# Differential heads with 128 queries of one sub-head to a score product, and both sub-heads joined before the turn

## The diff under test

The score tile of a differential head now has 128 queries of one sub-head on its partitions: two chunks of the prompt in one product, and 64 queries of the sample for both sub-heads side by side. Sub-head 0 contracts over the array's rows 0 to 63 and sub-head 1 over rows 64 to 127, into different banks, straight from `qk`; `qz` and its clearing are gone. The masked part of a prompt tile is filled through the bias. The memory units of layer 0 take the products on a quarter of the array that layer 1 used already. Once both sums are there, GpSimd scales the second sub-head's weights by -lam/sum in place, VectorE scales the first and adds the second (`join`), and three of the five turns are plain transposes; the sample's two turns still take the matrix. VectorE joins unit i+1 after the maxima of unit i+2, and the turn of unit i+1 waits for that.

```diff
 
+SQUARE = [(0, 0, 0, 0, 128), (1, 0, 128, 128, 256), (0, 1, 0, 384, 128), (1, 1, 128, 512, 256), (2, 1, 384, 768, 192)]
+SHARE = 96
+
+
 def attention_units(layer):
...
 
-            heads.append(dict(kind="diff", tile=t, q=[t] * 5, segs=CHUNKED,
-                              turn=[(0, 0, 0), (128, 1, 64), (256, 2, 128), (384, 2, 256),
-                                    (512, 3, 192), (640, 3, 320), (768, 4, 384), (896, 4, 448)]))
+            heads.append(dict(kind="diff", tile=t, q=[t] * 5, segs=SQUARE,
+                              turn=[(0, 0, 0), (128, 0, 128), (256, 0, 256), (768, 1, 384), (896, 1, 448)]))
             continue
...
             memt = sb("memt", [P, KD, N_MEM], F32, region)
-        with ExitStack() as region:
-            sb("under", [P, 4 * 640], F32, region)
-        qz = sb("qz", [P, 8, 5, P])
+        sb("under", [P, 8 * R])
+        bias_s = sb("bias_s", [P, H_A, 192])
+        sb("above", [P, 8 * R - H_A * 192])
 
...
                     pair = banks[2 * (i % 2):2 * (i % 2) + 2]
+                    if unit["kind"] == "diff":
+                        square_scores(unit["tile"], pair, i, u)
+                        return
                     last_of = {seg[1]: n for n, seg in enumerate(unit["segs"])}
...
                         first = n == 0 or unit["segs"][n - 1][1] != b
-                        qt, out = unit["q"][n], pair[b][:, at:at + keys]
-                        stationary = qz[:, qt, c, :]
+                        qt = unit["q"][n]
                         fox = unit["kind"] == "fox"
...
                         t = unit["tile"]
-                        if layer:
-
-                            for h in range(2):
-                                own = slice(HD * h, HD * h + HD)
-                                q = qk[own, qt, 64 * c:64 * c + 64]
-                                if fox:
-                                    keyed = [(kbT[own, t, 0:keys], 0)] if c < 4 else [
-                                        (ckT[own, t, :], 0), (kbT[own, t, ROWS_P:R], PAST)]
-                                elif unit["kind"] == "mem":
-                                    keyed = [(kmT[own, layer, t - 6, :], 0)]
-                                else:
-                                    keyed = [(cmk[own, qt - 6, :], 0)]
-                                for k, to in keyed:
-                                    last = mm(pair[b][own, at + to:at + to + k.shape[-1]], q, k, start=not fox,
-                                              stop=not fox or last_of[b] == n and to == keyed[-1][1])
-                        elif unit["kind"] == "mem":
-                            last = mm(out, stationary, kmT[:, layer, t - 6, :], start=True, stop=True)
-                        elif unit["kind"] == "mem_s":
-                            last = mm(out, stationary, cmk[:, qt - 6, :], start=True, stop=True)
-                        else:
-                            k = qk[:, 6 + t, :]
-                            if c < 4:
-                                last = mm(out, stationary, k[:, 0:keys], start=True, stop=True)
+                        for h in range(2):
+                            own = slice(HD * h, HD * h + HD)
+                            q = qk[own, qt if layer else qt + 6, 64 * c:64 * c + 64]
+                            if fox:
+                                keyed = [(kbT[own, t, 0:keys], 0)] if c < 4 else [
+                                    (ckT[own, t, :], 0), (kbT[own, t, ROWS_P:R], PAST)]
+                            elif unit["kind"] == "mem":
+                                keyed = [(kmT[own, layer, t - 6, :], 0)]
                             else:
-                                mm(out[:, 0:PAST], stationary, ckT[:, t, :], start=True, stop=True)
-                                last = mm(out[:, PAST:keys], stationary, k[:, ROWS_P:R], start=True, stop=True)
+                                keyed = [(cmk[own, qt - 6, :], 0)]
+                            for k, to in keyed:
+                                last = mm(pair[b][own, at + to:at + to + k.shape[-1]], q, k, start=not fox,
+                                          stop=not fox or last_of[b] == n and to == keyed[-1][1])
                         if last_of[b] == n:
+                            last.then_inc(s_ready, 1)
+
+                def square_scores(t, pair, i, u):
+
+                    if i >= 2:
+                        pe.wait_ge(s_taken, 2 * (u - 2) + 2)
+                    own = [slice(0, HD), slice(HD, P)]
+                    for at, rows, keys in ((0, slice(0, P), P), (P, slice(P, 2 * P), 2 * P)):
+                        for h in range(2):
+                            mm(pair[h][:, at:at + keys], qk[own[h], t, rows], qk[own[h], 6 + t, 0:keys],
+                               start=True, stop=True)
+                    sample = slice(ROWS_P, R)
+                    for b, at, keyed in ((0, 384, lambda o: ckT[o, t, 0:SHARE]), (1, 384, lambda o: ckT[o, t, SHARE:PAST]),
+                                         (1, 384 + PAST - SHARE, lambda o: qk[o, 6 + t, sample])):
+                        for o in own:
+                            k = keyed(o)
+                            last = mm(pair[b][o, at:at + k.shape[-1]], qk[o, t, sample], k, start=True, stop=True)
+                        if at != 384 or b == 0:
                             last.then_inc(s_ready, 1)
...
                             if diff:
-                                pe.wait_ge(w_ready, 2 * u + 1)
+                                pe.wait_ge(w_joined, u + 1)
                             else:
...
                                 pe.wait_ge(pt_second, u)
-                        if n == half:
-                            if diff:
-                                pe.wait_ge(w_ready, 2 * u + 2)
-                            else:
-                                pe.wait_ge(w_second, u - 5)
+                        if n == half and not diff:
+                            pe.wait_ge(w_second, u - 5)
                         rows = ew[u % 3][:, at:at + P]
-                        if diff:
-                            last = mm(aux[to // 256][:, to % 256:to % 256 + HD], rows, dg[:, u % 2, b, :],
+                        if diff and b == 1:
+                            if n == 3:
+                                pe.wait_ge(w_ready, u + 1)
+                            last = mm(aux[to // 256][:, to % 256:to % 256 + HD], rows, dg[:, u % 2, :],
                                       start=True, stop=True)
+                        elif diff:
+                            last = nc.tensor.transpose(aux[to // 256][:, to % 256:to % 256 + P], rows, ident[:])
                         else:
...
 
-            def query_blocks(src, t, g, scale, used=aux_free):
-
-                for e in range(2):
-                    half = slice(HD * e, HD * e + HD)
-                    last = stt(out=qz[half, t, :, HD * e:HD * e + HD],
-                               in0=src[half, :].rearrange("p (c r) -> p c r", c=5), scalar=g[half, :],
-                               in1=scale[half, 0:R].rearrange("p (c r) -> p c r", c=5), op0=ALU.mult, op1=ALU.mult)
-                last.then_inc(used, 1)
-
             def take_slot(f, dst, n, at, w):
...
 
-            def query_tile(f, src, t, name):
+            def query_tile(f, t, name):
                 dve.wait_ge(aux_ready, f + 1)
-                query_blocks(src, t, hgain(name), aux[f % 2])
+                query_scale(t, name, aux[f % 2], aux_free)
 
...
                         low = 192 - 64 * (c if c < 4 else 2)
-                        if unit["kind"] == "diff":
-                            add = bias8[:, unit["tile"], low:low + keys]
+                        out, scores = ew[u % 3][:, to:to + keys], banks[2 * (i % 2) + b][:, at:min(at + keys, 512)]
+                        if unit["kind"] == "diff" and c == 2:
+                            add = bias_s[:, unit["tile"], :].rearrange("p (b k) -> p b k", b=2)
+                            out = out.rearrange("p (b k) -> p b k", b=2)
+                            scores = pairs[i % 2][:].rearrange("p (b k) -> p b k", b=2)[:, :, at:at + SHARE]
+                        elif unit["kind"] == "diff":
+                            add = bias8[:, unit["tile"], 128 - 128 * c:128 - 128 * c + keys]
                         elif unit["kind"] == "fox":
...
                         last = nc.vector.tensor_tensor_reduce(
-                            out=ew[u % 3][:, to:to + keys], in0=banks[2 * (i % 2) + b][:, at:at + keys], in1=add,
+                            out=out, in0=scores, in1=add,
                             scale=-SCALE, scalar=-NEG, op0=ALU.add, op1=ALU.min, accum_out=nb[:, u % 2, n:n + 1])
...
 
+                def join(i):
+
+                    if i >= len(units) or units[i]["kind"] != "diff":
+                        return
+                    u = u0 + i
+                    dve.wait_ge(second_scaled, u + 1)
+                    for n, at, w in ((0, 0, P), (1, P, 2 * P)):
```

(64 more changed lines are left out.)

## What the kernel has to compute

```python
def core(qp, qb):
    visible = (kpos[None, :] // CHUNK) <= (qp[:, None] // CHUNK)
    bias = jnp.where(visible[None], rel_bias(qp, kpos, rel_table), NEG_INF)
    s = jnp.einsum('bqhcd,bkhcd->bchqk', qb, k_all).astype(f32) * SCALE + bias
    pm = jax.nn.softmax(s, axis=-1)
    w = pm[:, 0] - lam * pm[:, 1]
    return jnp.einsum('bhqk,bkhe->bqhe', w.astype(v_all.dtype), v_all)
```

## Baseline

| | before |
|---|---|
| time, median of 3 runs | 1270.56 us (1270.54 to 1270.71) |
| the profiled execution | 1270.87 us, span 1269.0 us |
| PE busy | 1259.1 us (99%) |
| PE weight loads (PEld) | 1241.4 us (98%) |
| DVE (VectorE) busy | 753.9 us (59%) |
| ACT (ScalarE) busy | 561.3 us (44%) |
| POOL (GpSimd) busy | 187.3 us (15%) |
| granted TensorE clock, mean | 1.0 of full speed |
| chain that ended last | PE 97%, ACT 1%, DVE 1% |

### Profiler output for the unedited kernel

How to read it: one execution, slowest core, us unless ns; L and a number is a source line. 1 busy time by engine, 2 the same in 40 slices (tenths; PEclk the granted TensorE clock), 3 DMA queues, 4 the chain that set the end, 5 groups by cost and what they waited for, 6 DMA issues and landing times.

```text
span 1269.0 us, 22398 instructions
## 1 busy us (share of the span) xinstructions
PE 1259.1 (99%) x8772; PEld 1241.4 (98%) x8772; DVE 753.9 (59%) x1135; ACT 561.3 (44%) x829; POOL 187.3 (15%) x206
## 2 busy tenths in 40 slices
PE   9999999999999999999999999999999999999999
PEld 8999999999998999999999999999997899999999
DVE  7766575555677656564555775554456765656433
ACT  6543453344276543433353443333355754343322
POOL 0120021146143000000122000001134420000000
PEclk9999999999999999999999999999999999999999
DMA  8364445643204443454443534354440134443343
GB/s 307 135 180 137 166 145 169 212 173 133 100 35 147 148 166 132 165 171 142 146 170 119 198 133 158 140 166 161 157 167 34 68 133 166 136 162 138 131 141 128
DMA packets 38829, 187.64 MB, mean 148 GB/s; under 512 B 4432, under 2 KB 13008, under 8 KB 23664
## 3 DMA queue, kind: packets, MB, share of 16 engines
q1 hardware_dynamic: 37296, 183.43, 41.7%
q0 software_dynamic: 1184, 3.13, 1.2%
q10 hardware_dynamic: 288, 0.24, 0.1%
HBM read 179.89 MB, written 6.90 MB: 147 GB/s over the span
## 4 chain that ended last, share of the span: by engine, by line
PE 97%; ACT 1%; DVE 1%; DMA 0%; issue 0%; SPq 0%; DVEq 0%; ACTq 0%
PE bank L504 30%; PE bank L506 30%; PE bank L505 30%; PE bank L918 1%; PE bank L780 1%; PE bank L741 1%; PE bank L783 1%; PE bank L750 1%; DMA raw<-in_w_ffn_in 0%; PE outs L530 0%; ACT ew L1321 0%; PE outs L532 0%; PE bank L552 0%; PE outs L817 0%; PE bank L545 0%
## 5 line engine op out<-in xcount | busy, mean ns | idle before, releaser
L504 PE MATMUL bank<-xhi,whi 128*128 128x320 f32 (+1 forms) x1760 | 545.8, 310 | 1.2 <-DVE wlo L1949 1.2
L506 PE MATMUL bank<-xhi,wlo 128*128 128x320 f32 (+1 forms) x1760 | 543.0, 309 | 0.0
L505 PE MATMUL bank<-xlo,whi 128*128 128x320 f32 (+1 forms) x1760 | 543.0, 309 | 0.0
L1562 DVE TENSOR_TENSOR wlo<-raw,whi 128x2048 fp32r<-128x2048 f32 (+1 forms) x176 | 361.5, 2054 | 235.7 <-ACT whi L1155 235.6
L1155 ACT ACTIVATE whi<-raw 128x2048 fp32r<-128x2048 f32 (+1 forms) x177 | 304.4, 1720 | 330.7 <-PE bank L506 325.0
L504 PEld LDWEIGHTS bank<-xhi,whi 128*128 128x128 f32 x1760 | 330.6, 188 | 3.7 <-issue 1.8
L505 PEld LDWEIGHTS bank<-xlo,whi 128*128 128x128 f32 x1760 | 330.7, 188 | 0.5
L506 PEld LDWEIGHTS bank<-xhi,wlo 128*128 128x128 f32 x1760 | 330.6, 188 | 0.0
L504 PE MATMUL bank<-hhi,whi 128*128 128x320 f32 x704 | 217.8, 309 | 0.0
L506 PE MATMUL bank<-hhi,wlo 128*128 128x320 f32 x704 | 217.5, 309 | 0.0
L505 PE MATMUL bank<-hlo,whi 128*128 128x320 f32 x704 | 217.5, 309 | 0.0
(11 more groups left out here) (236 smaller groups left out, 1051.7 us busy)
## 6 DMA issues: line engine op xcount, KB each, us to landing
raw<-in_w_ffn_in SPq DMA_DIRECT2D x85, 1024.0 KB, 4.8
raw<-in_w_ffn_out SPq DMA_DIRECT2D x64, 704.0 KB, 4.1
raw<-in_w_in_a SPq DMA_DIRECT2D x10, 1024.0 KB, 4.7
raw<-in_w_out SPq DMA_DIRECT2D x8, 1024.0 KB, 4.8
raw<-in_w_kv SPq DMA_DIRECT2D x6, 1024.0 KB, 4.7
raw<-in_w_mkv SPq DMA_DIRECT2D x4, 1024.0 KB, 4.8
raw<-in_w_in_b SPq DMA_DIRECT2D x4, 1024.0 KB, 4.8
raw<-in_w_ffn_in SPq DMA_DIRECT2D x6, 256.0 KB, 6.5
```

Source lines behind the costliest of these rows:

```text
L504: mm(acc, wh, mhi(ks[q]), start=start and q == 0, stop=False)
L505: mm(acc, wh, mlo(ks[q]), start=False, stop=False)
L506: last = mm(acc, wl, mhi(ks[q]), start=False, stop=stop and q == nk - 1)
L1562: tt(wlo[slot][:, 0:size], raw[slot][:, 0:size], f32(whi[slot][:, 0:size]), ALU.subtract).then_inc(lo_ready[slot], 1)
```

## On the chip

The kernel needs nearly the same time, 0.22% more.

The changed kernel took 1273.38 us (1271.99 to 1274.80), the one before 1270.70 us beside it. The ratio is 1.0022, with an interval of 1.0014 to 1.0030: 0.22% slower. The profiled execution took 1274.16 us, with a span of 1272.3 us against 1269.0 before, at a mean granted clock of 0.997 against 1.0.

The account below looks back on a forecast made before the run. TensorE was taken to set the pace in layer 0's six differential heads; of a 5.5 us ceiling, a new 4.8 us circle left six times 0.1 to 0.4 us, less about 0.5: 1 us net, 1269.5 us, between 1265.5 and 1274.

Parts of the forecast that it names:

- TensorE saves 0.9 us a head, 5.5 us in all: Layer 0's six differential heads: shorter turns save 0.65 us, scores fall from 1.7 to about 1.4 us.
- the price of a pair: Scores on half the rows: a pair costs about one full product, read from layer 1's 3.9 against 3.8 us.
- 5.5 us over six: that is the ceiling: Six differential heads of layer 0: the most that TensorE's shorter turns and scores could save, 0.9 us a head.
- TensorE's 5.20 of 5.20 us: Two neighbouring stretches at the differential heads: TensorE busy throughout, taken as the sign that it sets the pace.
- a circle through VectorE: Differential heads: turns wait for the join behind the next head's maxima; 4.8 us from turn to turn, against 4.9 before.
- GpSimd's 384 columns: Scaling of the second sub-head in the circle: about 1.0 us, from 505 ns for 192 columns and 399 for 128.
- The two joins: VectorE's last work in the circle before the handover to the turn: about 0.55 us.
- The named way to a slower kernel: GpSimd's scaling takes 1.7 us, not 1.0: circle 5.5 us, kernel near 1274 us; chance of slower overall 0.27.
- six times 0.1 to 0.4 us gained, about 0.5 us lost: Net over six differential heads: small gain each, part given back by memory-query root and split halves; 1 us in all.
- 4.9 us before: A head's time in the old kernel, from a 26.4 us stretch with six turns and five of everything else.

## Looking back

### Why the prediction was wrong

The forecast was 1269.5 us, 1 us faster; the kernel takes 1273.38 us, 0.22% slower than before.

**The main cause.** The two sub-heads are joined by a detour, GpSimd's scaling and VectorE's join. The next turn waits for it, and it holds VectorE's queue, which the program works off in order and in which the copy of the next turned weights stands. With the scaling alone left out the kernel took 1270.2 us, 3.2 us less and level with the kernel before; with the join left out too it took 1267.9 us. That the turn's own wait is not all of it was shown when TensorE waited for neither the join nor the scaling, but both were still done: the kernel took 1273.7 us, as slow as the change. The second and the fourth head then took 3.37 and 3.86 us, as short as without the work, so there the wait had been the limit. The head with the root of the memory queries, though, took 9.15 us against 5.32 without the work: TensorE waited 3.34 us instead of 1.10 for VectorE's copy and then ran at half clock. When the join was put earlier, so that VectorE stood 6.1 us for GpSimd instead of 1.8, the kernel took 1276.2 us; a lower clock, in all four executions, is a part of that. How the 3.2 us of the scaling divide among VectorE's standing, operations that lengthen each other and the clock, no run separates.

**That TensorE saves 0.9 us a head, 5.5 us in all, held, and was rather more.** The turn fell from 1.79 to 0.87 us up to the scores, the scores from 1.62 to 1.40 us, although the price of a pair had been read from products on a quarter of the array, not on half of its rows. But "5.5 us over six: that is the ceiling" was too high. With no scaling and no join at all the kernel gained 2.6 us, because TensorE then waited 1.2 and 0.8 us for copies of ScalarE and 1.1 us for the copy of VectorE behind the root. Before, TensorE's 5.20 of 5.20 us hid how little VectorE and ScalarE were ahead of it.

**That a circle through VectorE appears held** (turn, scores, maxima, scaling, join, next turn), **and its size for a plain head was nearly right**: 4.8 us were forecast, 5.04 us measured. GpSimd's 384 columns took 0.98 us (forecast 1.0). The two joins took 0.79 us where 0.55 was forecast; that is the term of this sum that was too small. The named way to a slower kernel, GpSimd needing 1.7 us for the scaling, is therefore not what happened; that the time came out near its 1274 us is chance.

**The step that failed is "six times 0.1 to 0.4 us gained, about 0.5 us lost".** It set the 4.8 us of a plain head against 4.9 us before, but those were a mean over five turns, the heads with extra work among them. The plain second head had taken 4.48 us, so a circle of 4.8 us was already 0.3 us slower there, and at 5.04 us it is 0.56 us slower. And it gave all extra work of VectorE half a microsecond together, although VectorE had been busy for 5.02 of 5.20 us in the stretch with the root, which left little room for a join of 0.55 us. From turn to turn the heads took 5.70, 5.04, 7.25, 5.65 and 4.85 us, against 5.33, 4.48, 5.33, 5.16 and 4.30 before: each one is longer, together 3.9 us, where 0.1 to 0.4 us less apiece had been forecast. Of the 1.9 us in the third, which holds the root of the memory queries, 0.84 us are the half clock of the profiled execution, and so are 0.61 us in the fourth, which without them would be no longer than before; both figures are estimates from the time at which the join was done and from the length of a turn at either clock. With the root cut to one column the kernel took 1271.7 us, 1.6 us less; the root stood in the kernel before as well, hidden behind TensorE. In the first head VectorE's late maxima made ScalarE's exponentials late, and its copy, the broadcast and the query scaling came behind these. In the fifth GpSimd was still at its subtraction when the reciprocal was there, and VectorE stood 1.38 us.

**What the prediction left out** is that VectorE's and GpSimd's operations lengthen each other. One operation of the root took 1.16 us beside GpSimd's subtraction and 0.48 us before, and the join of 256 columns ahead of the first turn took 1.08 us beside another such subtraction, against 0.48 us without one. The Trainium skill, page "SBUF — State Buffer", section "SBUF: two separate sides", says that a VectorE operation with two SBUF inputs and a GpSimd operation that reads SBUF share a pair of ports, which the one that starts first keeps for its whole instruction. By that rule VectorE's operation, begun 0.04 us after GpSimd's, would wait for the rest of its 0.86 us and need 1.30 us, an estimate; the trace has 1.16 us, so it agrees in the main. It does not agree everywhere: a join of 128 columns, begun 0.05 us after GpSimd's multiplication of 64 columns, took 0.40 us against 0.35 us with GpSimd idle, where the rule would add nearly 0.4 us.

**It also left out the clock.** TensorE's granted clock was 1.0 in every execution before. After the change it was 0.997 in four of eleven timed executions, which took 1273.62 to 1274.80 us; the six at 1.000 took 1271.99 to 1274.54 us, with a median of 1273.0, and one at 0.999 took 1272.64 us. In the profiled one the products ran at half speed (1.2 instead of 2.4 GHz) from 361.4 to 368.3 us, after a stretch in which TensorE had been busy for 3.54 of 5.00 us. So the executions with the lower clock took about 1.3 us more, and those at full clock are still 2.3 us slower than the kernel before. The idling does not bring it every time: in one execution of the experiments a stretch with TensorE busy for 3.13 of 5.00 us kept its full clock. The Trainium skill, page "TensorE: Matmul & The Clock Gate", section "What's actually happening", says that the array is throttled by default and that activity releases it. The trace agrees: 0.64 in the stretch behind that idling, and 1.00 again behind the stretch in which TensorE was busy for 5.00 of 5.00 us. No run here holds the clock fixed, so what it is worth by itself stays an estimate.

### What to carry to other kernels

Compare the forecast of a plain period with a plain period before, not with a mean that holds the heavy ones. An engine that is busy all the time can hide others that are nearly as late, so walk one period of every other queue before taking work from it: the saving ends at the next limit. Work added to an in-order queue, and the time that this queue then stands for another engine, is paid for by everything behind it, and most in the periods that already carry extra work. A wait removed at the consumer can bring nothing in all while the producer's queue is still held: here two heads became shorter, and the head with the root took it back.

### What the runs showed of the hardware that was not expected

GpSimd's multiplications by one or two per-partition factors hardly grew with the width: 439 ns for 64 columns, 448 for 128, 554 for 256 (means). One over 256 columns with a single factor took 919 ns in the same trace while VectorE was at its maxima; why stays open.

Products on half the array's rows ran two at once into different banks, and were as cheap as forecast: in the trace the two of a pair start 0.007 us apart, and the two pairs of the prompt's scores (128 and 256 keys) took 0.86 us from their start to the next product.
